# Two transformer-like blocks on one core: projections read the residual times the norm's gain, and the root is multiplied in behind them

**Profile.** One profiled execution on the slowest core, in us unless ns is written; L12 is line 12 of the kernel. 1 busy time (PEld: TensorE's weight loads), 2 busy tenths in 40 slices (PEclk: granted clock), 3 DMA queues, 4 the chain that ended last, 5 costly groups with the idle time before them and its releaser, 6 DMA issues.

```text
span 1875.0 us, 27059 instructions
## 1 busy us (share of the span) xinstructions
PE 1796.3 (96%) x11036; PEld 1548.6 (83%) x11036; DVE 1061.6 (57%) x1632; ACT 749.0 (40%) x1130; POOL 8.2 (0%) x10
## 2 busy tenths in 40 slices
PE   5999999999989999999799999999998799999997
PEld 2877777778868888888699999889988699999885
DVE  4455545554566666533656565757676666666323
ACT  4444434332243333322345555534454333333221
POOL 0000000000000000000000000000000000000000
PEclk9999999999989999999899999999998899999998
DMA  4222222223323332333122222122222123333331
GB/s 166 79 79 79 80 89 74 85 81 99 91 67 97 95 101 90 102 90 100 36 90 68 58 69 67 57 68 70 67 67 59 57 91 91 91 91 92 101 101 56
DMA packets 44187, 154.24 MB, mean 82 GB/s; under 512 B 5776, under 2 KB 6032, under 8 KB 44064
## 3 DMA queue, kind: packets, MB, share of 16 engines
q1 hardware_dynamic: 44064, 152.51, 27.4%
HBM read 150.39 MB, written 2.10 MB: 81 GB/s over the span
## 4 chain that ended last, share of the span: by engine, by line
PE 90%; DVE 6%; ACT 2%; issue 1%; SPq 1%; DMA 0%; ACTq 0%; DVEq 0%
PE ps L549 88%; PE ps L553 2%; DVE full L1376 1%; DVE u_lo L1206 1%; ACT arena L840 1%; DVE arena L1209 1%; DVE arena L1216 1%; DVE h_res L1206 0%; ACT r_bc L840 0%; DMA w_raw<-weights 0%; ACT full L840 0%; DVE w_lo L1206 0%; ACT w_hi L840 0%; SPq L517 0%; DVE r_bc L1206 0%
## 5 line engine op out<-in xcount | busy, mean ns | idle before, releaser
L549 PE MATMUL ps<-u_hi,w_hi 128*128 128x264 f32 (+3 forms) x2376 | 654.2, 329 | 31.2 <-DVE u_lo L1206 29.4
L549 PE MATMUL ps<-u_hi,w_lo 128*128 128x264 f32 (+3 forms) x2376 | 645.0, 325 | 0.0
L549 PE MATMUL ps<-u_lo,w_hi 128*128 128x264 f32 (+3 forms) x2376 | 642.4, 324 | 0.0
L1206 DVE TENSOR_TENSOR w_lo<-w_raw,w_hi 128x1024 fp32r<-128x1024 f32 x280 | 343.0, 1225 | 256.9 <-ACT w_hi L840 240.5
L549 PEld LDWEIGHTS ps<-u_hi,w_hi 128*128 128x128 f32 (+1 forms) x2376 | 397.9, 190 | 86.5 <-issue 34.6
L549 PEld LDWEIGHTS ps<-u_lo,w_hi 128*128 128x128 f32 (+1 forms) x2376 | 397.7, 190 | 36.6 <-issue 0.8
L549 PEld LDWEIGHTS ps<-u_hi,w_lo 128*128 128x128 f32 (+1 forms) x2376 | 398.4, 190 | 35.2 <-issue 1.0
L840 ACT ACTIVATE w_hi<-w_raw 128x1024 fp32r<-128x1024 f32 x280 | 296.9, 1061 | 209.0 <-PE ps L549 174.5
L1216 DVE SCALAR_TENSOR_TENSOR ffn<-ps,par,ffn 128x512 f32<-128x512 f32 (+2 forms) x176 | 132.1, 751 | 163.0 <-ACT ffn L840 159.8
L840 ACT ACTIVATE arena<-ps 128x512 f32<-128x512 f32 (+7 forms) x218 | 97.2, 485 | 246.9 <-PE ps L549 148.5
L840 ACT ACTIVATE ffn<-ps,par 128x512 f32<-128x512 f32 x88 | 64.5, 733 | 297.0 <-PE ps L549 297.0
(11 more groups left out here) (129 smaller groups left out, 1431.0 us busy)
## 6 DMA issues: line engine op xcount, KB each, us to landing
w_raw<-weights SPq DMA_DIRECT2D x280, 512.0 KB, 3.6
h_res<-xT SPq DMA_DIRECT2D x4, 512.0 KB, 5.5
outT<-h_res SPq DMA_DIRECT2D x8, 256.0 KB, 2.1
cst<-consts SPq DMA_DIRECT2D x1, 992.0 KB, 9.2
par<-params SPq DMA_DIRECT2D x1, 243.5 KB, 7.3
msk<-cmask SPq DMA_DIRECT2D x1, 128.0 KB, 9.8
h_res<-metaT SPq DMA_DIRECT2D x1, 64.0 KB, 9.0
arena<-w_alpha SPq DMA_DIRECT2D x1, 32.0 KB, 9.6
```

What stands on the lines that cost most here:

```text
L549: return nc.tensor.matmul(out, lhsT, rhs, start=start, stop=stop)
L1206: return V.tensor_tensor(out, a, b, op)
```

**Starting point.**

| what | value |
|---|---|
| median of 3 runs | 1873.97 us (1869.32 to 1874.61) |
| profiled execution, its own time / its span | 1876.75 us / 1875.0 us |
| TensorE busy | 1796.3 us, 96% |
| VectorE busy | 1061.6 us, 57% |
| ScalarE busy | 749.0 us, 40% |
| chain that ended last | PE 90%, DVE 6%, ACT 2% |
| TensorE waits for VectorE's u_lo (line 1206) | 29.4 us in 15 waits |
| TensorE waits for VectorE's r_bc (line 1206) | 24.7 us in 5 waits |
| ScalarE, one activation from PSUM to ffn | 733 ns, x88 |

**Task.**

```python
def rmsnorm_2(x, w):
    xf = x.astype(jnp.float32)
    y = xf * lax.rsqrt(jnp.mean(xf * xf, axis=-1, keepdims=True) + EPS)
    return (y * w.astype(jnp.float32)).astype(x.dtype)

# first block (512 positions, width 1024)
u = rmsnorm(h, g_mix[l]);  z = u @ w_in[l]       # linear attention, conv, window attention, gates
...
h = h + merged @ w_o[l]
u = rmsnorm(h, g_ffn[l])
hid = causal_dwconv(u @ w_up[l], ffn_conv_w[l])
h = h + (silu(hid[..., :D_FF]) * hid[..., D_FF:]) @ w_down[l]
h = rmsnorm(h, g_final)
# second block (16 meta positions put in front, 528 in all)
u = rmsnorm_2(h, norm1_w[l]);  proj = u @ w_in[l]    # HGRN2 (q, f, i, g) and Mamba-2 (z, xBC, dt)
...
h = h + jnp.concatenate([out_a, out_b], axis=-1) @ w_out[l]
h = h + conv_glu_ffn(rmsnorm_2(h, norm2_w[l]), ffn_w_up[l], ffn_conv_w[l], ffn_conv_b[l], ffn_w_down[l])
y = rmsnorm_2(h, final_norm_w);  return y[:, N_META:, :]
```

**Modification.** ScalarE and VectorE split residual times gain (`raw`), each tile as soon as it is complete, and the projections read that. The sums over features are issued by TensorE inside the first or third group of the projection (`SUMS_AT`), the root follows on ScalarE, and VectorE multiplies every projection's accumulator by the root as it empties it; what ScalarE did from PSUM it now does from the SBUF copy. In the two up-projections the taps and the product are made one group later (`finish_up`). At the double norm between the blocks the second root is taken from the sum of squares times the final gain plus eps times the plain sum, so that one pass suffices; the residual's own scaling is spread over later steps. The loads at the start are reordered. The convolution of the state-space inputs takes its first tap on VectorE instead of ScalarE, and the factor 0.5 moves into its taps.

```diff
 def slot_of(g):
-    return g % SLOTS1 if g < FIRST2 else SLOTS1 + (g - FIRST2) % SLOTS2
+    return g % SLOTS1 if g < FIRST2 else SLOTS1 + (g - FIRST2 + 1) % SLOTS2
 
...
         for k in range(KD):
+            if which != "final":
+                put(kind, at[k], ("raw", (which, k)))
             put(kind, at[k], ("square", (which, k)))
+        if which == "norm1":
+            put(kind, at[-1], ("bounds", 0))
         put(kind, at[-1], ("norm", which))
-    put("down", KD - 1, ("bounds", 0))
-    put("hf", 0, ("second_start", 0))
-    put("hq", 0, ("second_start", 1))
+    put("up", (2, 0), ("raw_meta", 0))
+    put("hf", 0, ("second_start", 4))
...
-    steps = [("square", ("g_mix", k)) for k in range(KD)] + [("norm", "g_mix")]
+    steps = [("raw", ("g_mix", 0)), ("raw", ("g_mix", 1)), ("slab", 0)]
+    steps += [("raw", ("g_mix", k)) for k in range(2, KD)] + [("slab", 1)]
+    steps += [("square", ("g_mix", k)) for k in range(KD)]
     for g in range(NG):
+        if GROUPS[g][:2] == ("gk", 0):
+            steps.append(("norm", "g_mix"))
         steps.append(("group", g))
         steps.extend(after[g])
     return steps
...
+SUMS_AT = {GROUP_OF[("gk", 0)]: ("g_mix", 0), GROUP_OF[("up", (0, 0))]: ("g_ffn", 5),
+           GROUP_OF[("hf", 0)]: ("norm1", 6), GROUP_OF[("up2", (0, 0))]: ("norm2", 5)}
+ROOT_AT = {0: "g_mix", GROUP_OF[("up", (0, 0))]: "g_ffn", GROUP_OF[("hf", 0)]: "norm1",
+           GROUP_OF[("up2", (0, 0))]: "norm2"}
...
             x_v = xT.rearrange("(k p) t -> p k t", p=P)
-            for k in range(0, KD, 2):
-                sp.dma_start(h_res[:, k:k + 2, META:T2], x_v[:, k:k + 2, :]).then_inc(x_in[k // 2], 16)
             sp.dma_start(par[:, :], params).then_inc(par_in, 16)
+            sp.dma_start(h_res[:, 0:2, META:T2], x_v[:, 0:2, :]).then_inc(x_in[0], 16)
             for s in range(SLABS):
 
                 if s >= RAW:
@@ -516,8 +536,11 @@
                 n = min(PER, len(UNITS) - PER * s) * UNIT
                 sp.dma_start(w_raw[:, s % RAW, 0:n], weights[s, :, 0:n]).then_inc(w_in[s % RAW], 16)
                 if s == 0:
-                    sp.dma_start(cst[:, :], consts).then_inc(par_in, 16)
-                    sp.dma_start(msk[:, :], cmask).then_inc(par_in, 16)
+                    for k in range(2, KD, 2):
+                        sp.dma_start(h_res[:, k:k + 2, META:T2], x_v[:, k:k + 2, :]).then_inc(x_in[k // 2], 16)
...
                 for n, (_, _, _, op, i) in enumerate(units):
+                    if g in SUMS_AT and SUMS_AT[g][1] == n:
+                        norm(SUMS_AT[g][0])
...
                 if which == "norm1":
                     pe.wait_ge(meta_sum, 1)
                     mm(ps[:, 5, 0:META], ones[:, :], ffn[:, 4, 0:META])
-                    pe.wait_ge(sq2_added, KD - 1)
-                    last = mm(ps[:, 6, :], ones[:, :], ffn[:, 0, :])
+                    mm(ps[:, 6, :], ones[:, :], r_bc[:, 0:SEQ])
+                    pe.wait_ge(scaled_sum, 1)
+                    mm(ps[:, 7, :], ones[:, :], ffn[:, 0, :]).then_inc(sum_ok, 1)
+                    return
+                for a, b in halves(n):
+                    last = mm(pf[:, first + a:first + b], ones[:, :], r_bc[:, a:b])
                 last.then_inc(sum_ok, 1)
...
                 elif kind == "gate":
-                    n = MERGE.index(i)
-                    if n >= 2:
-
-                        evacuated(act, g - 3)
-                    elif n == 0:
-                        act.wait_ge(tile_lo, TILE_NO[("y", 2 * GLA_H - 1)])
-                    f(mrg[:, KD + n % 2, :], x, ACT.Tanh, scale=0.5).then_inc(free, 1)
+                    gate = mrg[:, KD + MERGE.index(i) % 2, :]
+                    evacuated(act, g)
+                    f(gate, gate, ACT.Tanh, scale=0.5).then_inc(gate_ok, 1)
...
+                    if half:
+                        act.wait_ge(up_ok, j + 1 + (0 if kind == "up" else FT))
+                        f(ffn[:, 4 + j % 2, :], ffn[:, (j % 2) * 2, :], ACT.Silu).then_inc(silu_ok, 1)
                     dst = ffn[:, (j % 2) * 2 + half, :]
                     if j >= 2:
 
                         act.wait_ge(tile_lo, TILE_NO[(a, j - 2)])
+                    evacuated(act, g)
+                    x = full[:, g % 2, 0:columns(g)[1] - columns(g)[0]]
                     if kind == "up":
                         f(dst, x, ACT.Identity, scale=pc("fconv", 3 * c + 2)).then_inc(act_part, 1)
                     else:
                         f(dst, x[:, META - USED:], ACT.Identity, scale=pc("fconv2", 3 * c + 2),
                           bias=pc("fconvb2", c)).then_inc(act_part, 1)
...
+            def raw(which_k):
+                which, k = which_k
+                if (which, k) == ("g_mix", 0):
+                    exp_ln()
+                    act.wait_ge(par_in, 16)
+                if (which, k) == ("norm1", 0):
+                    act.wait_ge(gain1_ok, 1)
+                residual_ready(act, which, k)
+                c0, c1 = norm_columns(which)
+                f(u_hi[:, k, c0:c1], h_res[:, k, c0:c1], ACT.Identity, scale=gain_of(which, k)).then_inc(u_hi_ok, 1)
+
+            def raw_meta(_):
+                act.wait_ge(meta_in, 16)
+                for k in range(KD):
+                    last = f(u_hi[:, k, 0:META], h_res[:, k, 0:META], ACT.Identity, scale=pc("norm1", k))
+                last.then_inc(meta_hi_ok, 1)
...
                 if which == "norm1":
-                    r1, t = e2[:, 0, META:T2], e2[:, 1, META:T2]
-                    root(r1, pf[:, first:first + n], D).then_inc(first_rstd, 1)
                     f(r_bc[:, 0:META], ps[:, 5, 0:META], ACT.Ln, scale=1.0 / D, bias=pc("eps"))
-                    act.wait_ge(scaled_sum, 1)
-                    link(f(r_bc[:, META:T2], t, ACT.Ln, scale=1.0 / D, bias=pc("eps")))
+                    link(f(r_bc[:, META:T2], ps[:, 7, :], ACT.Ln, scale=1.0 / D, bias=pc("eps2")))
                     f(r_bc[:, :], r_bc[:, :], ACT.Exp, scale=-0.5).then_inc(rstd_ok, 1)
-                    c0, n = 0, T2
+                    root(e2[:, 3, META:T2], ps[:, 6, :], D).then_inc(first_rstd, 1)
                 else:
                     root(r_bc[:, 0:n], pf[:, first:first + n], D).then_inc(rstd_ok, 1)
-                if which != "final":
-                    for k in range(KD):
-                        act.wait_ge(u_full, KD * i + k + 1)
-                        f(u_hi[:, k, c0:c1], full[:, k % 2, 0:n], ACT.Copy).then_inc(u_hi_ok, 1)
...
+            def scaled(out, x, s, r):
+                return V.scalar_tensor_tensor(out=out, in0=x, scalar=s, in1=r, op0=ALU.mult, op1=ALU.mult)
...
+            def finish_up():
+
+                if pending[0] is None:
+                    return
+                g = pending[0]
+                pending[0] = None
+                kind, (j, half), _ = GROUPS[g]
+                c = FT * half + j
+                x, dst = full[:, g % 2, :], ffn[:, (j % 2) * 2 + half, :]
+                dve.wait_ge(act_part, PART_NO[g])
+                if kind == "up":
+                    link(madd(dst[:, 1:], x[:, 0:SEQ - 1], pc("fconv", 3 * c + 1), dst[:, 1:]))
+                    last = madd(dst[:, 2:], x[:, 0:SEQ - 2], pc("fconv", 3 * c), dst[:, 2:])
+                else:
+                    o = META - USED
+                    link(madd(dst, x[:, o - 1:o - 1 + SEQ], pc("fconv2", 3 * c + 1), dst))
+                    last = madd(dst, x[:, o - 2:o - 2 + SEQ], pc("fconv2", 3 * c), dst)
+                if not half:
+                    last.then_inc(up_ok, 1)
+                    return
+                link(last)
+                dve.wait_ge(silu_ok, j + 1 + (0 if kind == "up" else FT + M2_T + 2 * M2_G))
+                link(mul(ffn[:, 6, :], ffn[:, 4 + j % 2, :], dst))
+                parts(a_hi[:, j, :], a_lo[:, j, :], ffn[:, 6, :])
...
                 x = acc(g)
-                if kind in BOTH:
-                    dve.wait_ge(act_part, PART_NO[g])
-                elif kind in ("y", "wo", "down", "oh", "om", "down2", "cx", "cb"):
-                    product_done(dve, g)
-                if kind in ("gr", "hg"):
-                    gate = (g_gate if kind == "gr" else h_gate)[:, i % 2, :]
-                    twice_silu(gate, gate, x).then_inc(free, 1)
+                n = columns(g)[1] - columns(g)[0]
+                r = r_bc[:, 0:n]
+                if kind == "hq":
+
+                    dve.wait_ge(act_part, PART_NO[GROUP_OF[("hf", i)]])
+                    link(V.tensor_scalar(f2[i % 2], f2[i % 2], lb1[:, i:i + 1], lb[:, i:i + 1], ALU.mult, ALU.add))
+                    V.tensor_scalar(k2, f2[i % 2], -1.0, 1.0, ALU.mult, ALU.add).then_inc(f_ok, 1)
+                product_done(dve, g)
+                if g in ROOT_AT:
+                    dve.wait_ge(rstd_ok, NORMS.index(ROOT_AT[g]) + 1)
+                if kind == "ga":
+                    mul(ga_sb[0:GLA_RANK, :], x[0:GLA_RANK, :], r[0:GLA_RANK, :]).then_inc(free, 1)
+                elif kind == "gq":
+
```

(169 more changed lines are left out.)

164 lines of the change are left out of this document (56 added, 108 removed).

**Outcome.**

| | before | changed |
|---|---|---|
| median | 1874.1 us (1869.32 to 1874.61, 4 runs) | 1884.99 us (1884.6 to 1889.5, 4 runs) |
| profiled execution, span | 1875.0 us | 1883.3 us |
| TensorE / VectorE / ScalarE busy | 1796.3 / 1061.6 / 749.0 us | 1800.7 / 1163.6 / 735.7 us |
| chain: PE / DVE / ACT | 90 / 6 / 2% | 79 / 11 / 6% |

What follows compares the result with a forecast made beforehand. The prediction took TensorE, 90% of the chain of waits, to bound the kernel, the rest lying mostly at the norms. 40 us less and 11 more made 29 us faster: 1845 us, range 1827 to 1864.

Steps and rivals of the forecast that it cites:

- Elsewhere VectorE is about 60% busy: Outside the up-projections and the state-space stage: VectorE about 60% busy, with no added time entered in the sum.
- The other side that the prediction named: Both up-projections and state-space stage: in-order VectorE falls behind 1 us a pair or tile, about 55 us, 1889 us; slower 0.05.
- The start: First norm: first weights land ahead of most of the input, TensorE having waited 6.8 of 13.3 us; gives 11 us.
- the norm ahead of the first up-projection: Second norm, a 16.0 us stretch: TensorE goes on while the root is made; gives back about 11 us.
- the double norm: Third norm, between the blocks, a 22.7 us stretch: TensorE goes on while the root is made; gives back about 16 us.
- the last one: Fourth norm, a 14.1 us stretch: the gap gives 8 us.
- The first block's up-projection: VectorE needs 10.2 us plus a dozen handovers a pair, against TensorE's 10.4 us; costs 0.3 us a pair, 7 us.
- The state-space stage: Two more passes a tile, but accumulators come free sooner; costs 4 us.
- The end of the output projection: Before the fourth norm, about nine groups: each gains a ScalarE copy and VectorE subtraction, 0.75 us each, partly exposed; costs 6 us.

**Why the forecast of 29 us faster was wrong.**

**What made the kernel slower: ScalarE was put in line behind VectorE, with a result that TensorE needs behind it.** In every HGRN2 head but the first ones, ScalarE's tanh of the next forget gate used to read the accumulator directly. With the root multiplied on VectorE it must wait for VectorE, which works in its own order and empties that accumulator only after the whole preparation of the head, 9.3 us of mostly small operations. Behind the tanh in ScalarE's order stands the root for the output of an earlier head, and TensorE's next product waits for that. TensorE stood 4.15 us in a head that had no wait before, 24.9 us in six heads. Six heads grew by 38.5 us, from 31.9 to 38.3 us each. With nothing changed but the order on ScalarE, the root ahead of the tanh, the kernel took 1845.5 us instead of 1885.0, and a head 31.91 us. With nothing changed but the order on VectorE, the accumulator emptied in the middle of the preparation, it took 1845.1 us. And the kernel before, with only this wait added and no work moved, went from 1875.8 to 1913.5 us. The new order on ScalarE also saves it two table loads a head; the new order on VectorE saves none and gains as much, so the loads are not the cause.

**Not the amount of VectorE's work.** It rose by 102 us in all, and from 18.5 to 21.0 us in a head. The kernel with the order on ScalarE changed has those 21.0 us too and its heads are no longer than those of the kernel before. Leaving out VectorE's multiplication of the values, in a place away from the tanh, did not help: 1888.9 us. The preparation itself did become 1.1 us longer (8.2 to 9.3 us). That is part of the 4.15 us, but only behind the new wait; with the root ahead of the tanh TensorE does not wait in these heads at all.

**The step of the prediction that failed** is the sentence "Elsewhere VectorE is about 60% busy", with which everything outside the up-projections and the state-space stage, the HGRN2 heads included, was put at no cost. They cost 38.5 us. The share was about right, 55% of the longer heads and 66% of heads of the old length, and says nothing here: what counted was the moment in VectorE's order at which one accumulator is emptied, who waits for it, and what stands behind the waiter. The timeline of the kernel before had it all: VectorE's preparation ended at 1082.2 us, ScalarE's tanh ran at 1078.6, the root behind it was ready at 1082.12, and TensorE came for it at 1083.56. There were 1.4 us of slack, and the change moved the tanh behind the preparation, 3.6 us or more.

**The other side that the prediction named** gave 1889 us, 4 us from what was measured, by VectorE falling behind in both up-projections and in the state-space stage. The number came near by chance: TensorE was busy throughout the windows of both up-projections (227.8 and 244.2 us), and only the state-space stage lost time, 12.4 us.

**The clock takes its share.** The waits of the six heads sum to 24.9 us, the loss to 38.5; the rest is matmuls at a lower clock. The granted clock was 1.00 over a head of the kernel before and 0.91 to 0.95 over heads with a stand of 4.15 us. In one head it was 0.53 in the 5.1 us behind the stand and 1.00 in the stretch after that, that is, it was at 1.2 GHz for most of the first stretch and then at 2.4 GHz. With stands of 0.3 us a head, in the kernel that empties the accumulator in the middle of the preparation, it stayed at 1.00. The Trainium skill, TensorE: Matmul & The Clock Gate, section HAM oscillation — how this bites in real kernels, describes a kernel that waits for a DMA in every tile and starts each tile at the low clock; this trace agrees for waits on another engine, with 0.53 behind the stand.

**The gains at the norms were forecast well.** The start was to give 11 us and gave 13.9; the norm ahead of the first up-projection 11 us and 11.1 (together with that up-projection, which was to take 7 us back); the double norm 16 us and 15.8; the last one 8 us and 10.1 (together with the second up-projection). With the wait in the heads out of the way the change is worth 30 us, 1845.5 against 1875.8 us, the total that was forecast. That agreement is partly luck, as the next points show, since terms missed in both directions; and the first block's mixers, put at nothing, lost 3.6 us, with 3.3 us of waits for ScalarE in six places where the kernel before has none.

**The first block's up-projection cost nothing** where 7 us were expected. VectorE's chain for a pair of groups was put at 10.2 us and a dozen handovers, against TensorE's 10.4 us, from 229.4 us for all 44 groups. But that window holds 990 matmuls, at 24 a group 41 groups, so a pair takes TensorE 11.1 us. VectorE was busy for 172.3 us of the changed kernel's 227.8 us there, 8.4 us a pair, and TensorE for all of them. How much of the rest of VectorE's time were handovers and waits was not measured.

**The state-space stage cost 12.4 us where 4 were expected**: 8.5 us from the heads to the first matmul of the output projection, and 3.9 us from there to the last seven groups of that projection. The first part is of the same kind as in the heads: the softplus at the step sizes began 3.4 us after VectorE had started its preparation in the kernel before (1173.1 against 1169.7) and 10.1 us after it in the changed one (1181.5 against 1171.4), because VectorE empties that accumulator last. Emptying it early made this stretch 2.3 us shorter. Placing the root ahead of the softplus and the tanh changed nothing in its length: the wait of 5.1 us at its start went, and one of 7.3 us for ScalarE, which itself waited for VectorE's taps, stood behind it. How the rest divides between added passes on VectorE and the order of the engines was not isolated and stays open.

**The end of the output projection cost 5.3 us** where 6 were expected, but the 6 was worked out from about nine groups in a window of 178 matmuls, which at 24 a group are seven. TensorE waited there for the residual's update on VectorE for 5.1 us instead of 1.5 us. Whether ScalarE's added copies or VectorE's added passes make it later was not tested.

**The wait added to the kernel before cost 38 us** where 16 were expected of that run, since a table load of ScalarE also got behind it. The root then came 4.9 us later against VectorE's preparation; less the 1.4 us of slack that makes 3.5 us, and TensorE's wait was 3.59 us. The load takes 1.28 us in the trace. The Trainium skill, ScalarE: Activation LUTs, section What ACT_TABLE_LOAD costs, states about 1283 ns for the load, and the trace agrees. That section of the Trainium skill also states about 1380 ns of drain with every switch, which this trace does not show: in the kernel before a tanh ends at 1079.23 us, the load runs from 1079.29 to 1080.57, and the next activation starts at 1080.59. The load's place, ahead of a wait or behind it, decided here whether it cost anything.

**What to carry to other kernels.**

When work moves from one engine to another, look not only at how busy the receiving engine is but at where in its order the moved instruction lands: everything that reads its result inherits the wait for all that stands ahead, and so does everything behind the reader on the reader's own engine. Take one period of the loop from the timeline, write down when each result that TensorE needs is ready and when TensorE comes for it, and compare that slack with the shift. Read the moment at which TensorE comes from its first instruction that needs the result. If the shift is longer, put the result that TensorE needs ahead of the new wait, or empty the accumulator in the middle of the long sequence; either order alone was worth 40 us here (1845.5 and 1845.1 us against 1885.0).

**What the runs showed of the hardware.**

A stand of TensorE of about 4 us in each head of 38 us took the mean granted clock of the head to between 0.91 and 0.95, with 0.53 in the 5.1 us right behind one such stand, and made the loss half as long again as the waits themselves: 38.5 us for 24.9 us of waits. Stands of 0.3 us left it at 1.00.

A table load of ScalarE took 1.28 us. In the kernel before, the one at 1079.29 us started 0.06 us after the activation ahead of it ended, and the next activation started 0.02 us after it.
